# Layer norm with its first half's tiles set closer together, and three output tiles opened k by k behind it

## The chip, the core and the metric

The kernel runs on one core of a Trainium2 chip. The core has TensorE (PE in the rows, with its weight loads as PEld), VectorE (DVE), ScalarE (ACT), GpSimd (POOL) and SyncE (SP). Each engine runs its own list of instructions in order; semaphores make one engine wait for another. The metric is the device time of one execution in microseconds, as a median over runs.

## The reference

Two layers of a decoder trunk, applied to a prompt of 512 tokens and to 8 samples of 8 tokens, 576 columns in all. What matters here is the tail of each layer and what follows it:

```python
x = layer_norm(DEEPNORM_ALPHA * x + merged @ w_out, ln1_g, ln1_b)
hdn = jnp.square(jax.nn.relu(x @ w_up))
x = layer_norm(DEEPNORM_ALPHA * x + hdn @ w_down, ln2_g, ln2_b)
```

`merged` comes from three gated branches (a short convolution, a retention and a cross-attention), all of which start from `proj = x @ w_in`. So each layer norm but the last is followed at once by a product that reads its result: `x @ w_up` behind the first norm of a layer, the next layer's `x @ w_in` behind the second. All is float32.

## The kernel before

**Layout.** Activations are kept transposed: 1024 features are 8 tiles (k = 0 to 7) of 128 partitions, with the 576 columns along the free axis, in two halves of 288. A value x is held as two rounded parts, `x_hi` and `x_lo`. An output tile of 128 features is a sum over 8 k of three matmuls for each half (hi by hi, lo by hi, hi by lo), so 24 matmuls of 128x288 for each half, into one of the four banks of `gp` (bank j for tile j of a four).

**Weights.** SyncE loads weights into `stage`; POOL splits each tile's weights into `w_hi` (line 368, one instruction) and `w_lo` (line 371, four), in a ring of four slots. A slot is split anew once PE has finished the tile that used it (`tile_done`), and PE waits for `split_done` before it uses it.

**Banks.** PE may write a bank when it has been emptied. For that there are two counters, `pair_free[0]` for banks 0 and 1 and `pair_free[1]` for banks 2 and 3; PE waits for a value that counts every tile of the pair so far.

**The tail of a layer.** `closing_four` (line 472) makes the last four tiles of the product before a norm, all four for the first half of the columns, then for the second. VectorE adds them to the residual `r` (`add_half(h, k)`, line 1627, for k = 4 to 7; for h = 1 it adds one to `pair_free[j // 2]`, j = k - 4). It keeps the running sum and the running sum of squares (`half_sums`, `half_square`); ScalarE makes the squares. PE averages both over the partitions (`norm_stats`, line 513, four pairs of matmuls at line 500).

**The norm.** For each half: `variance`, a square root on ScalarE (`root_of`), `inverse` (a reciprocal, line 1660), then for each k `centre` (line 1663), `scale` (line 1666), ScalarE's `high` (line 1203, which writes `x_hi`) and `low` (line 1672, which writes `x_lo` and raises `x_ready[h]`). `normal(h, k)` is `centre` of k+1, `scale` of k and `low` of k-1. While VectorE does the first half, the second half's sums are still being made, by instructions that stand between the `normal`s in VectorE's list (lines 1728 to 1748) and between the `high`s in ScalarE's (lines 1205 to 1232).

**The product behind it.** `four_a` (line 439) opens the first four tiles on the first half: tiles 0 and 1 k by k, as each `x_ready[0]` comes, with the second half's `norm_stats` after k = 3; then tiles 2 and 3. `four_b` (line 455) does the same on the second half, where a bank must first be emptied of the first half's result by ScalarE: `start_next(j)` is one relu (line 1237) behind the first norm, and three copies that turn the rotary halves (lines 926 to 928) behind the second. Such an opening stands at four places: at the start of the program (on the input), behind the first norm of either layer, and behind the second norm of the first layer. The very last norm has no product behind it. Inside `may_start_a` the wait for the banks is:

```python
pe.wait_ge(pair_free[j // 2], l * (TILES // 2) + t // 2 + 1)
```

Of the kernel before, what the change touches and what calls it, by code (L numbers as in the profile page):

```python
# [33 lines left out]
KT = D // P  # L34
# [71 lines left out]
def layers(nc, xT, memT, kT_cache, v_cache, conv_state, ret_state, w_in, w_conv_out, w_ret_out,  # L106
# [132 lines left out]
    tile_done = sem("tile_done")  # L239
# [16 lines left out]
    half_done = sem("half_done")  # L256
# [134 lines left out]
    def _(pe):  # L391
# [35 lines left out]
        def half_rows(j, half, hi, lo, ks):  # L427

            for k in ks:
                for n, (w, x) in enumerate(((w_hi, hi), (w_hi, lo), (w_lo, hi))):  # L430
                    last = mm(gp[:, j, 0:HALF], w[:, j, k * P:(k + 1) * P], x(k, half), start=(k == n == 0),  # L431
                              stop=(k == KT - 1 and n == 2))
            return last

        def may_start_a(l, t, j):
            pe.wait_ge(split_done, l * TILES + t + j + 1 + RING)
            pe.wait_ge(pair_free[j // 2], l * (TILES // 2) + t // 2 + 1)

        def four_a(l, t, ks_between):

            for j in range(2):
                may_start_a(l, t, j)
            for k in range(KT):
                pe.wait_ge(x_ready[0], x_count(l, t) + k + 1)
                for j in range(2):
                    last = half_rows(j, 0, *X, [k])
                    if k == KT - 1:
                        last.then_inc(half_done, 1)
                if k == KT // 2 - 1:
                    ks_between()  # L450
            for j in (2, 3):
                may_start_a(l, t, j)
                half_rows(j, 0, *X, range(KT)).then_inc(half_done, 1)

        def four_b(l, t, bank_free):

            for j in range(2):
                pe.wait_ge(bank_free, l * 4 + j + 1)
            for k in range(KT):
                pe.wait_ge(x_ready[1], x_count(l, t) + k + 1)  # L460
                for j in range(2):
                    last = half_rows(j, 1, *X, [k])
                    if k == KT - 1:
                        last.then_inc(tile_done, 1)
            for j in (2, 3):
                pe.wait_ge(bank_free, l * 4 + j + 1)
                half_rows(j, 1, *X, range(KT)).then_inc(tile_done, 1)

        def x_count(l, t):
            return l * 16 + (8 if t >= T_FF else 0)  # L470
# [21 lines left out]
        X = (tiles_of(x_hi), tiles_of(x_lo))  # L492
# [43 lines left out]
        for l in range(DEPTH):  # L536
# [185 lines left out]
            for i in range(4):  # L722
                t = T_KV + i
# [184 lines left out]
    def _(act):  # L908
# [14 lines left out]
        for l in range(DEPTH):  # L923
# [237 lines left out]
            def norm(x, start_next):  # L1161
# [16 lines left out]
                def square(h, k):  # L1178
                    if h == 0:
                        act.wait_ge(added_a, n * 4 + k - 4 + 1)  # L1180
                    else:
                        act.wait_ge(pair_free[(k - 4) // 2],
                                    l * (TILES // 2) + (T_WO + 4, TILES - 4)[x] // 2 + 1 + k % 2 + 1)
                    if k < 6:
                        act.wait_ge(sq_added, n * 3 + k - 2)
                    else:
                        act.wait_ge(half_sq_added[h], n * 3 + k - 5)
                    act_fn(sq[:, k % 2, COLS[h]], r[:, k, COLS[h]], ACT.Square).then_inc(half_sq[h], 1)
# [5 lines left out]
                def root_of(h):  # L1194
                    act.wait_ge(lvar_in, n * 2 + h + 1)
                    act_fn(var[:, COLS[h]], var[:, COLS[h]], ACT.Sqrt).then_inc(lstd_in, 1)
# [11 lines left out]
                square(0, 7)  # L1208
                mean_square(0)
                root_of(0)  # L1210
                square(1, 4)
                high(0, 0)
                square(1, 5)
                high(0, 1)
                square(1, 6)
                high(0, 2)
                high(0, 3)
                square(1, 7)
                for k in range(4, KT):
                    high(0, k)  # L1220
                mean_square(1)
                root_of(1)
                start_next(0)
                start_next(1)
                for k in range(3):
                    high(1, k)
                start_next(2)
                for k in range(3, 5):
                    high(1, k)
                start_next(3)  # L1230
                for k in range(5, KT):
                    high(1, k)

            def relu_first_half(j):
# [37 lines left out]
    def _(dve):  # L1272
# [26 lines left out]
        for l in range(DEPTH):  # L1299
# [302 lines left out]
            def norm(x, ahead):  # L1602
# [123 lines left out]
                half_square(0, 6)  # L1726
                add_half(0, 7)
                variance(0)
                add_half(1, 4)
                half_sums(1, 4)  # L1730
                inverse(0)
                centre(0, 0)
                normal(0, 0)
                add_half(1, 5)
                half_square(1, 4)
                half_sums(1, 5)
                normal(0, 1)
                add_half(1, 6)
                half_square(1, 5)
                half_sums(1, 6)  # L1740
                normal(0, 2)
                half_square(1, 6)
                normal(0, 3)
                add_half(1, 7)
                for k in range(4, KT):
                    normal(0, k)
                finished(0)
                variance(1)
                inverse(1)
                centre(1, 0)  # L1750
                for k in range(KT):
# [132 lines left out]
```

## Time and profile before

| | |
|---|---|
| time, median of 3 runs | 2241.53 us (2239.97 to 2242.13) |
| the profiled execution's own time | 2223.44 us |
| its span, first to last instruction | 2221.6 us |
| mean granted TensorE clock | 0.992 of full speed |
| PE busy | 2161.7 us, 97% |
| POOL busy | 1398.9 us, 63% |
| DVE busy | 962.5 us, 43% |
| ACT busy | 332.3 us, 15% |

PE is busy nearly all of the span, so what is left to gain or to lose lies in the few places where PE waits. Those are found in the view of the waits, and the timeline at such a place shows which engine was late and why. Matmuls overlap, so the distance between two starts, not the length of one, is what a matmul takes: 0.13 us at full clock.

### The profile page before, as it was taken

To read this page: it belongs to the slowest core of one execution; us is meant where nothing else is said; L and a number is where in the kernel's file an instruction comes from. 1 tells how busy PE (TensorE), PEld (TensorE's weight loads), DVE (VectorE), ACT (ScalarE), POOL (GpSimd) and SP (SyncE) were. 2 spreads that over 40 slices of the span, in tenths; PEclk is the share of its full clock that TensorE was granted. 3 is DMA by queue.
4 is the path that set the end of the run, shared out by engine and by line. 5 is a ranking of instruction groups with operands and counts; after the bars stand their busy time and mean duration, and the time that the engine had idled before them with its cause. 6 is when DMAs were issued, how large, how long until landed. Compare 5 with 4: busy or idle time off the path is not lost.

```text
span 2221.6 us, 39895 instructions
## 1 busy us (share of the span) xinstructions
PE 2161.7 (97%) x16468; PEld 2116.2 (95%) x16468; DVE 962.5 (43%) x1450; ACT 332.3 (15%) x584; POOL 1398.9 (63%) x1620
## 2 busy tenths in 40 slices
PE   6999999999999999999999999999999999999997
PEld 6998999999998999999999989999999989999996
DVE  6236500443368622324691562005424793324147
ACT  2122101032013100000141220010410221000002
POOL 5743558655684967767666446776456757767672
PEclk9999999999999999999999999999999999999998
DMA  4323524234321223222223153242352212222221
GB/s 159 112 76 97 169 77 134 84 105 133 115 95 58 96 76 96 76 91 80 72 63 104 58 171 114 95 125 73 106 172 78 94 58 95 77 95 76 95 76 43
DMA packets 199794, 214.96 MB, mean 97 GB/s; under 512 B 5233, under 2 KB 192625, under 8 KB 199537
## 3 DMA queue, kind: packets, MB, share of 16 engines
q1 hardware_dynamic: 168832, 170.14, 24.3%
q10 hardware_dynamic: 30832, 42.90, 5.8%
q8 instruction: 105, 1.72, 0.3%
q14 instruction: 25, 0.20, 0.0%
HBM read 199.06 MB, written 13.97 MB: 96 GB/s over the span
## 4 chain that ended last, share of the span: by engine, by line
PE 90%; DVE 6%; POOL 2%; issue 1%; ACT 0%; DMA 0%; POOLq 0%; ACTq 0%; SPq 0%; DVEq 0%
PE gp L405 64%; PE gp L421 7%; PE gp L431 7%; PE qb L500 6%; PE gp L556 5%; POOL w_lo L371 1%; PE qb L531 1%; DVE r L1663 1%; DVE r L1757 1%; DVE r L1666 1%; DVE x_lo L1672 1%; POOL w_hi L368 1%; PE gp L741 1%; DVE dacc L1619 0%; DVE qb L1660 0%
## 5 line engine op out<-in xcount | busy, mean ns | idle before, releaser
L371 POOL TENSOR_TENSOR w_lo<-stage,w_hi 128x256 fp32r<-128x256 f32 x1280 | 1043.0, 845 | 28.0
L368 POOL TENSOR_SCALAR w_hi<-stage 128x1024 fp32r<-128x1024 f32 (+1 forms) x336 | 358.4, 1067 | 755.1 <-PE gp L405 447.0
L405 PE MATMUL gp<-x_hi,w_hi 128*128 128x288 f32 x2176 | 465.7, 296 | 2.7 <-ACTq L955 1.7
L405 PE MATMUL gp<-x_hi,w_lo 128*128 128x288 f32 x2176 | 462.5, 294 | 0.0
L405 PE MATMUL gp<-x_lo,w_hi 128*128 128x288 f32 x2176 | 462.2, 294 | 0.0
L405 PEld LDWEIGHTS gp<-x_hi,w_hi 128*128 128x128 f32 x2176 | 348.7, 188 | 6.2 <-issue 4.5
L405 PEld LDWEIGHTS gp<-x_lo,w_hi 128*128 128x128 f32 x2176 | 348.6, 188 | 0.0
L405 PEld LDWEIGHTS gp<-x_hi,w_lo 128*128 128x128 f32 x2176 | 348.5, 188 | 0.0
L405 PE MATMUL gp<-b_hi,w_hi 128*128 128x288 f32 x1408 | 301.4, 296 | 0.0
L405 PE MATMUL gp<-b_hi,w_lo 128*128 128x288 f32 x1408 | 298.3, 293 | 0.0
L405 PE MATMUL gp<-b_lo,w_hi 128*128 128x288 f32 x1408 | 298.1, 293 | 0.0
L405 PEld LDWEIGHTS gp<-b_hi,w_hi 128*128 128x128 f32 x1408 | 225.2, 188 | 3.5 <-issue 3.1
L405 PEld LDWEIGHTS gp<-b_lo,w_hi 128*128 128x128 f32 x1408 | 224.9, 188 | 0.0
L405 PEld LDWEIGHTS gp<-b_hi,w_lo 128*128 128x128 f32 x1408 | 224.8, 188 | 0.0
L1771 DVE TENSOR_TENSOR relu<-relu 128x576 f32<-128x576 f32 (+1 forms) x72 | 76.5, 1063 | 170.2 <-ACT relu L1252 170.2
L1790 DVE TENSOR_TENSOR r<-r,gp 128x576 f32<-128x576 f32 x48 | 36.2, 754 | 244.5 <-PE gp L405 244.5
L1252 ACT ACTIVATE relu<-gp 128x576 f32<-128x576 f32 x56 | 36.6, 653 | 597.4 <-PE gp L405 584.6
L431 PE MATMUL gp<-x_hi,w_hi 128*128 128x288 f32 x256 | 80.6, 315 | 34.0 <-POOL w_lo L371 19.9
L556 PE MATMUL gp<-w_lo,x_hi 128*128 128x256 f32 x320 | 90.6, 283 | 0.0
L556 PE MATMUL gp<-w_hi,x_hi 128*128 128x256 f32 x320 | 90.6, 283 | 0.0
L556 PE MATMUL gp<-w_hi,x_lo 128*128 128x256 f32 x320 | 90.6, 283 | 0.0
L920 ACT ACTIVATE gate<-gp,vec 128x576 f32<-128x576 f32 x48 | 35.6, 742 | 354.4 <-PE gp L405 302.7
(225 smaller groups left out, 3081.1 us busy)
## 6 DMA issues: line engine op xcount, KB each, us to landing
stage<-in_w_in SPq DMA_DIRECT2D x64, 1024.0 KB, 5.6
stage<-in_w_up SPq DMA_DIRECT2D x32, 1024.0 KB, 5.4
stage<-in_w_down SPq DMA_DIRECT2D x32, 1024.0 KB, 5.1
stage<-in_w_ret_out SPq DMA_DIRECT2D x8, 1024.0 KB, 5.1
stage<-in_w_mem_kv SPq DMA_DIRECT2D x8, 1024.0 KB, 5.1
stage<-in_w_out SPq DMA_DIRECT2D x8, 1024.0 KB, 5.1
s_in_c<-in_ret_state ACTq DMA_DIRECT2D x8, 512.0 KB, 4.8
out_ret_sample<-s_in_c ACTq DMA_DIRECT2D x8, 512.0 KB, 3.8
```

Of the source, the lines that this page charges most:

```text
L368: nc.gpsimd.tensor_scalar(hi, raw, 1.0, 1.0, ALU.mult, ALU.mult).then_inc(hi_done, 1)
L371: ins = nc.gpsimd.tensor_tensor(lo[:, k:k + 2, :], raw[:, k:k + 2, :], hi[:, k:k + 2, :].bitcast(F32), ALU.subtract)
L405: last = mm(gp[:, 2 * (i % 2) + half, 0:HALF], w[:, i % 4, k * P:(k + 1) * P], x(k, half), start=(n == 0), stop=(n == 3 * nk - 1))
L421: last = mm(gp[:, 2 * i + half, 0:HALF], w[:, t % 4, k * P:(k + 1) * P], x[:, k, half * HALF:(half + 1) * HALF], start=(k == n == 0), stop ...
L431: last = mm(gp[:, j, 0:HALF], w[:, j, k * P:(k + 1) * P], x(k, half), start=(k == n == 0), stop=(k == KT - 1 and n == 2))
L500: return mm(out, lhsT, rhs, start=start, stop=stop, **({"skip_group_check": True} if shared else {}))
L531: return nc.tensor.transpose(out, in_, ident[0:p, 0:p])
L556: last = mm(out, x[:, k, first:first + P], w[:, i:i + 2, k * P:(k + 1) * P], start=(n == 0), stop=(n == 3 * KT - 1))
L920: ins = act_fn(halves(gate[:, i, :]), pair(i % 2), ACT.Sigmoid, bias=vcol(V_BG + br * KT + tile))
L1252: act_fn(halves(relu[:, i % 2, :]), pair(i % 2), ACT.Relu).then_inc(relu_in, 1)
L1771: glink(vec_.tensor_tensor(t, t, t, ALU.mult))
L1790: vec_.tensor_tensor(halves(r[:, m, :]), halves(r[:, m, :]), pair(m % 2), ALU.add).then_inc(pair_free[m % 2], 1)
```

## The change

It has three parts. In `four_a` and `four_b` the tiles done k by k are 0, 1 and 2, and tile 3 follows alone. In VectorE's list the steps of the second half's sums stand in other places among the first half's `normal`s, with `variance(1)` now before `normal(0, 6)`. In ScalarE's list the `square`s and `high`s are set accordingly, the last two `high`s of the first half come after `root_of(1)`, and `start_next(0)`, `(1)` and `(2)` come before the second half's first `high`. No instruction is added or taken away on any engine. The moved steps issue no DMA.

```diff
@@ -438,33 +438,31 @@
 
         def four_a(l, t, ks_between):
 
-            for j in range(2):
+            for j in range(3):
                 may_start_a(l, t, j)
             for k in range(KT):
                 pe.wait_ge(x_ready[0], x_count(l, t) + k + 1)
-                for j in range(2):
+                for j in range(3):
                     last = half_rows(j, 0, *X, [k])
                     if k == KT - 1:
                         last.then_inc(half_done, 1)
                 if k == KT // 2 - 1:
                     ks_between()
-            for j in (2, 3):
-                may_start_a(l, t, j)
-                half_rows(j, 0, *X, range(KT)).then_inc(half_done, 1)
+            may_start_a(l, t, 3)
+            half_rows(3, 0, *X, range(KT)).then_inc(half_done, 1)
 
         def four_b(l, t, bank_free):
 
-            for j in range(2):
+            for j in range(3):
                 pe.wait_ge(bank_free, l * 4 + j + 1)
             for k in range(KT):
                 pe.wait_ge(x_ready[1], x_count(l, t) + k + 1)
-                for j in range(2):
+                for j in range(3):
                     last = half_rows(j, 1, *X, [k])
                     if k == KT - 1:
                         last.then_inc(tile_done, 1)
-            for j in (2, 3):
-                pe.wait_ge(bank_free, l * 4 + j + 1)
-                half_rows(j, 1, *X, range(KT)).then_inc(tile_done, 1)
+            pe.wait_ge(bank_free, l * 4 + 4)
+            half_rows(3, 1, *X, range(KT)).then_inc(tile_done, 1)
 
         def x_count(l, t):
             return l * 16 + (8 if t >= T_FF else 0)
@@ -1208,27 +1206,26 @@
                 square(0, 7)
                 mean_square(0)
                 root_of(0)
+                high(0, 0)
                 square(1, 4)
-                high(0, 0)
                 square(1, 5)
                 high(0, 1)
+                high(0, 2)
                 square(1, 6)
-                high(0, 2)
                 high(0, 3)
+                high(0, 4)
                 square(1, 7)
-                for k in range(4, KT):
-                    high(0, k)
+                high(0, 5)
                 mean_square(1)
                 root_of(1)
-                start_next(0)
-                start_next(1)
-                for k in range(3):
-                    high(1, k)
-                start_next(2)
-                for k in range(3, 5):
+                high(0, 6)
+                high(0, 7)
+                for j in range(3):
+                    start_next(j)
+                for k in range(4):
                     high(1, k)
                 start_next(3)
-                for k in range(5, KT):
+                for k in range(4, KT):
                     high(1, k)
 
             def relu_first_half(j):
@@ -1726,26 +1723,28 @@
                 half_square(0, 6)
                 add_half(0, 7)
                 variance(0)
-                add_half(1, 4)
-                half_sums(1, 4)
                 inverse(0)
                 centre(0, 0)
                 normal(0, 0)
+                add_half(1, 4)
                 add_half(1, 5)
+                normal(0, 1)
+                add_half(1, 6)
+                normal(0, 2)
+                half_sums(1, 4)
                 half_square(1, 4)
                 half_sums(1, 5)
-                normal(0, 1)
-                add_half(1, 6)
+                normal(0, 3)
                 half_square(1, 5)
                 half_sums(1, 6)
-                normal(0, 2)
                 half_square(1, 6)
-                normal(0, 3)
+                normal(0, 4)
                 add_half(1, 7)
-                for k in range(4, KT):
-                    normal(0, k)
+                normal(0, 5)
+                variance(1)
+                normal(0, 6)
+                normal(0, 7)
                 finished(0)
-                variance(1)
                 inverse(1)
                 centre(1, 0)
                 for k in range(KT):
```

In the rows below the changed kernel's line numbers are up to three lower than those of the kernel before; each row's operands tell which step it is. PE's list at the first opening of the program (the same stands at the three others), kernel before with -, changed kernel with +; `pair_free0` and `pair_free1` are the two counters of the banks:

```order
 L390 UNCONDITIONAL_BRANCH [waits barrier_Pool_Activation_PE_DVE_SP_release]
-L431 MATMUL gp<-x_hi,w_hi 128x288 [waits pair_free0,split_done,x_ready0]
+L431 MATMUL gp<-x_hi,w_hi 128x288 [waits split_done,pair_free0,pair_free1,x_ready0]
+L431 MATMUL gp<-x_lo,w_hi 128x288
+L431 MATMUL gp<-x_hi,w_lo 128x288
+L431 MATMUL gp<-x_hi,w_hi 128x288
 L431 MATMUL gp<-x_lo,w_hi 128x288
 L431 MATMUL gp<-x_hi,w_lo 128x288
```

The first matmul of an opening waits for `pair_free1` as well, and nine matmuls instead of six stand before the next wait for x.

VectorE's list behind the first norm of the first layer, kernel before, around the emptying of the last bank (`r<-r,gp`, which waits for `tile_done`), with `dacc` and `sqacc` the sum and the sum of squares:

```order
L1648 TENSOR_TENSOR sqacc<-sqacc,sq 128x288 [waits half_sq1]
L1663 TENSOR_TENSOR r<-r,qb 128x288 [waits half_sq_added1]
L1666 SCALAR_TENSOR_TENSOR r<-r,vec,qb 128x288 [waits dve_step]
L1672 SCALAR_TENSOR_TENSOR x_lo<-r,vec,x_hi 128x288 [waits xh_in0]
L1636 TENSOR_TENSOR r<-r,gp 128x288 [waits tile_done]
L1663 TENSOR_TENSOR r<-r,qb 128x288 [waits pair_free1]
L1666 SCALAR_TENSOR_TENSOR r<-r,vec,qb 128x288 [waits dve_step]
L1672 SCALAR_TENSOR_TENSOR x_lo<-r,vec,x_hi 128x288 [waits xh_in0]
L1663 TENSOR_TENSOR r<-r,qb 128x288
L1666 SCALAR_TENSOR_TENSOR r<-r,vec,qb 128x288 [waits dve_step]
L1672 SCALAR_TENSOR_TENSOR x_lo<-r,vec,x_hi 128x288 [waits xh_in0]
L1663 TENSOR_TENSOR r<-r,qb 128x288
```

The changed kernel around the same step:

```order
L1645 TENSOR_TENSOR sqacc<-sqacc,sq 128x288 [waits half_sq1]
L1616 TENSOR_TENSOR dacc<-dacc,r 128x288 [waits half_sq_added1]
L1645 TENSOR_TENSOR sqacc<-sqacc,sq 128x288 [waits half_sq1]
L1660 TENSOR_TENSOR r<-r,qb 128x288 [waits half_sq_added1]
L1663 SCALAR_TENSOR_TENSOR r<-r,vec,qb 128x288 [waits dve_step]
L1669 SCALAR_TENSOR_TENSOR x_lo<-r,vec,x_hi 128x288 [waits xh_in0]
L1633 TENSOR_TENSOR r<-r,gp 128x288 [waits tile_done]
L1660 TENSOR_TENSOR r<-r,qb 128x288 [waits pair_free1]
L1663 SCALAR_TENSOR_TENSOR r<-r,vec,qb 128x288 [waits dve_step]
L1669 SCALAR_TENSOR_TENSOR x_lo<-r,vec,x_hi 128x288 [waits xh_in0]
L1652 SCALAR_TENSOR_TENSOR var<-qb,shift 128x288 [waits side_full3,mean_sq_in]
L1660 TENSOR_TENSOR r<-r,qb 128x288
```

The emptying of the last bank now stands one k later, behind the `x_lo` of k = 3 instead of k = 2, and the second half's variance stands four instructions after it instead of behind the last `x_lo`. The emptying of bank 0 and the first addition to `dacc`, which stood ahead of the reciprocal, now stand behind it too.

## Rows read from the trace of the kernel before

**Rows 1.** The page, its first line.

```profile
span 2221.6 us, 39895 instructions
```

**Rows 2.** Waits of PE: line <- releaser: us in total, times, longest.

```profile
PE gp L431 <- POOL w_lo L371: 19.9, 1, 19.9
PE gp L431 <- DVE x_lo L1672: 14.1, 9, 2.4
```

**Rows 3.** Timeline at 694 us, PE: start, us, instruction [idle before <- releaser].

```profile
694.25 0.29 PE L431 MATMUL gp<-x_hi,w_hi 128*128 128x288 f32 x1
700.51 0.61 PE L431 MATMUL gp<-x_hi,w_hi 128*128 128x288 f32 x1 [1.86 <-DVE x_lo L1672]
704.40 1.11 PE L500 MATMUL qb<-dacc,table_sb 128*128 128x288 f32 x2
...
729.08 0.42 PE L405 MATMUL gp<-x_hi,w_hi 128*128 128x288 f32 x2
```

**Rows 4.** Timeline at 676 to 721 us, DVE.

```profile
676.39 0.46 DVE L1619 TENSOR_TENSOR dacc<-dacc,r 128x288 f32<-128x288 f32 x1
...
685.34 1.12 DVE L1619 TENSOR_TENSOR dacc<-dacc,r 128x288 f32<-128x288 f32 x1
...
686.50 1.96 DVE L1660 RECIPROCAL qb<-var 128x288 f32<-128x288 f32 x1
...
700.38 0.44 DVE L1636 TENSOR_TENSOR r<-r,gp 128x288 f32<-128x288 f32 x1
...
701.77 0.97 DVE L1672 SCALAR_TENSOR_TENSOR x_lo<-r,vec,x_hi 128x288 fp32r<-128x288 f32 x1
...
708.42 1.96 DVE L1660 RECIPROCAL qb<-var 128x288 f32<-128x288 f32 x1 [0.51 <-ACT var L1196]
...
720.99 0.52 DVE L1672 SCALAR_TENSOR_TENSOR x_lo<-r,vec,x_hi 128x288 fp32r<-128x288 f32 x1 [0.18 <-ACT x_hi L1203]
```

**Rows 5.** Timeline at 683 us, ACT.

```profile
683.85 0.44 ACT L1196 ACTIVATE var<-var 128x288 f32<-128x288 f32 x1 [0.67 <-DVE var L1655]
```

**Rows 6.** Timeline at 694 and 722 us, POOL.

```profile
694.82 3.29 POOL L371 TENSOR_TENSOR w_lo<-stage,w_hi 128x256 fp32r<-128x256 f32 x4
...
722.73 1.25 POOL L368 TENSOR_SCALAR w_hi<-stage 128x1024 fp32r<-128x1024 f32 x1 [20.31 <-PE gp L431]
724.07 3.32 POOL L371 TENSOR_TENSOR w_lo<-stage,w_hi 128x256 fp32r<-128x256 f32 x4
```

**Rows 7.** Timeline of the first 50 us, PE, then POOL.

```profile
19.89 0.58 PE L431 MATMUL gp<-x_hi,w_hi 128*128 128x288 f32 x1 [19.89 <-POOL w_lo L371]
...
25.79 0.42 PE L431 MATMUL gp<-x_hi,w_hi 128*128 128x288 f32 x1
...
48.20 0.42 PE L405 MATMUL gp<-x_hi,w_hi 128*128 128x288 f32 x2
...
20.98 3.31 POOL L371 TENSOR_TENSOR w_lo<-stage,w_hi 128x256 fp32r<-128x256 f32 x4
...
41.86 1.05 POOL L368 TENSOR_SCALAR w_hi<-stage 128x1024 fp32r<-128x1024 f32 x1 [13.17 <-PE gp L431]
43.00 3.67 POOL L371 TENSOR_TENSOR w_lo<-stage,w_hi 128x256 fp32r<-128x256 f32 x4
```

**Rows 8.** Timeline at 1121 to 1157 us, DVE, ACT, PE.

```profile
1120.97 1.96 DVE L1660 RECIPROCAL qb<-var 128x288 f32<-128x288 f32 x1 [0.51 <-ACT var L1196]
...
1134.06 0.52 DVE L1672 SCALAR_TENSOR_TENSOR x_lo<-r,vec,x_hi 128x288 fp32r<-128x288 f32 x1 [0.18 <-ACT x_hi L1203]
...
1122.68 0.41 ACT L926 ACTIVATE rot<-gp 128x288 f32<-128x288 f32 x1 [1.75 <-PE gp L431]
...
1156.66 0.51 PE L405 MATMUL gp<-x_hi,w_hi 128*128 128x288 f32 x2 [1.67 <-ACTq L955]
```

**Rows 9.** Timeline at 2208 us, DVE.

```profile
2208.47 0.46 DVE L1655 SCALAR_TENSOR_TENSOR var<-qb,shift 128x288 f32<-128x288 f32 x1 [0.90 <-ACT shift L1192]
2209.43 1.96 DVE L1660 RECIPROCAL qb<-var 128x288 f32<-128x288 f32 x1 [0.51 <-ACT var L1196]
```


## Prediction

> **What bounds the kernel now.** The page and the waits of PE come first. Of the span of 2221.6 us [rows 1] PE waits at few places [rows 2]: 19.9 us at the start, for the split weights of its first two tiles, and 14.1 us in nine pieces for `x_lo`. Those nine are three at each of the three openings behind a norm. The timelines there show a pattern that repeats with the same distances, so the one at 694 us stands for all three. PE opens at 694.25, stops three times, and reaches the second half's statistics at 704.40, where matmuls are 0.24 apart instead of 0.13 [rows 3]: the granted clock fell from 2.4 to 1.2 GHz while PE stood idle in pieces. The next four's first product starts at 729.08. VectorE sets this pace: reciprocal at 686.50, last bank emptied at 700.38, second reciprocal at 708.42, last `x_lo` at 720.99 [rows 4]. POOL splits the next weights in the same stretch, and while it does VectorE's adds of two SBUF operands take up to 1.12 us instead of 0.46 [rows 4].
>
> **Part 1: what the third tile waits for.** Tile 2 lies in bank 2, and its wait on `pair_free[1]` counts banks 2 and 3 together, so it holds until `add_half(1, 7)` has emptied bank 3. That wait now stands before the first matmul of the opening; tiles 0 and 1 are queued behind it on PE, though their banks have long been empty. Before, the same wait stood after both of them.
>
> **Part 2: when bank 3 is emptied now.** The root of the first half ends at 683.85 + 0.44 = 684.29 [rows 5], and the reciprocal now follows at once, 2.2 us earlier than 686.50. From there to `add_half(1, 7)` VectorE took 13.9 us (686.50 to 700.38). Into that stretch come: the emptying of bank 0 (0.46), its sum (1.12, at 685.34) and one more k of centre, scale and low (about 1.9: from 700.38 + 0.44 to 701.77 + 0.97). And VectorE now gets to `add_half(1, 6)` too early: tile 2 of the closing four is done 24 matmuls before 694.25, at 691.1, while the reciprocal and eight instructions of 0.5 end at 690.3; idle 0.9. Sum: 700.38 - 2.2 + 0.5 + 1.1 + 1.9 + 0.9 = 702.6. Neighbouring instructions overlap by some 0.1, so I take 702.3. PE opens at 702.8, not 694.25. That is 8.5 us without a matmul, where before the three stops came to 4.7. By then `x_lo` of k = 0 to 3 are there, so none of them is waited for; but none was worked on either.
>
> How long the sums take is the open price. All ten instructions of two SBUF operands in the stretch could run at about 0.46, 0.35 less each in the mean: then PE opens 3.4 earlier. All could take 1.12: some 2 later. I keep to the mixture that the trace shows, since POOL's splits last until after 702 there (its third ends at 694.82 + 3.29 = 698.1 [rows 6], and a fourth follows).
>
> The Trainium skill gives a float32 `tensor_tensor` (N + 151) / 0.96 ns (VectorE: DVE Perf Modes, section on SBUF-source ops and their fixed extra latency): 457 ns for 288 columns, an estimate by that page. The trace agrees with POOL idle (0.46) and not beside POOL's splits (up to 1.12); by the page alone the sum below would be 16.8, which is rival 3.
>
> **Part 3: from the opening to the next four.** Terms at 694 us:
> - k = 0 to 3 of three tiles: 36 matmuls of 0.132, 4.75. The clock is down after such a pause. At the program's start 24 matmuls took 5.9 us (19.89 to 25.79 [rows 7]), 2.7 more than at full clock; in the stops at 700 us some 1.9 was lost. I take 2.2. So 709.75.
> - From the statistics to the second reciprocal it took 4.0 us (704.40 to 708.42), 0.8 of it by the low clock and ScalarE's queue; now six instructions (centre, two scales, three lows) stand between `variance(1)` and that reciprocal, 3.1 us, 0.5 of which lay idle for the root. So 3.2 + 2.6 = 5.8, and the reciprocal is at 715.55: 7.1 later.
> - PE meanwhile: statistics 1.9, k = 4 1.2, then it waits about 1.2 for `x_lo` of k = 5, which stands behind `variance(1)`; k = 5 to 7 3.6, tile 3 3.2. Second half from 720.85.
> - The second half's `x_lo` come 7.1 later, the last at 728.6; nine matmuls for each k take 1.2 us, so k = 7 ends at about 730.5.
> - `tile_done` of tile 0, which starts POOL's next split, now comes when tile 3 alone is left (3.2 us) instead of two tiles (6.4). One split takes 4.66 (722.73 to 724.07 + 3.32 [rows 6]); it starts at about 730.1, ends at 734.75, PE goes on at 735.0. Before: 729.08. Price 5.9, at 694 us and the same at 1790 us.
>
> The Trainium skill (TensorE: Matmul & The Clock Gate, section "What's actually happening") says that the low clock is the default and that activity lifts it. By that each of the three openings would begin as the program does, with 2.7 lost instead of 2.2: 1.5 more in the sum.
>
> **Behind the second norm of the first layer** (1107 us) the reciprocal also comes 7.1 later. There `start_next` is three copies of 0.41 (at 1122.68 [rows 8]); three of these now stand before the second half's first `high`: 3.8 us from about 1129.5, so `x_hi` of k = 0 comes at 1133.8 and VectorE's chain loses another 1.2. VectorE then turns the rotary halves without a gap, and PE already waited for that chain at 1156.66 [rows 8]; so the whole delay of the last `x_lo` (1134.06 before), 8.3, is passed on to PE.
>
> **The program's start.** The third tile's split ends at 20.98 + 3.31 = 24.29 [rows 7], and PE, at 19.89 before, now opens 0.2 after it: 4.6 later. POOL's next split began 22.0 us after the opening (41.86); 21 more matmuls (2.8) now stand before tile 0's last: 24.5 + 22.0 + 2.8 = 49.3. It takes 4.8 (41.86 to 43.00 + 3.67), so the next product starts at 54.25 instead of 48.20. Price 6.05, the tiles' order included. Nothing between this and 694 us waits for anything but PE, so nothing absorbs it.
>
> **The end.** The last norm has no product behind it. `variance(1)` waits there for PE and ScalarE at 2208.47 [rows 9] and I leave it there, the earlier reciprocal being used up by the inserted steps; but between it and the reciprocal (2209.43) now stand a centre and two scales, 1.4 us instead of 0.5. Price 0.9.
>
> **Sum.** 6.05 + 5.9 + 8.3 + 5.9 + 0.9 = 27.0 us. The profiled execution took 2223.44 us in all for its span of 2221.6; it would take 2250.5. The median of the runs stands 18 us above that execution, and I add the same 27.0 to it: 2268.5 us, 1.2% slower.
>
> **Rivals.**
> 1. *The intended gain.* If bank 3 did not decide, PE would open at 694.25 with nine matmuls for each k and the stops would shrink. At most the 4.7 of stops and 1.9 of clock vanish three times (19.8), less 4.6 at the start and 0.9 at the end: 14 us faster, 2227. It decides from the point where `add_half(1, 7)` ends before about 695. Against it: the list names `pair_free1` on the first matmul, and VectorE cannot empty bank 3 before 694.4, with all of VectorE's list from 686.50 on in front. 3%.
> 2. *Gains and losses cancel* (2241.5): needs an opening near 698, with the start's loss made up. Nothing in the rows gives that. 2%.
> 3. *Shorter sums.* VectorE runs at 0.46 beside POOL: 3.4 less at each of the three openings, 27.0 - 10.2 = 16.8, 2258. For it: VectorE's list in the stretch is another one. Against: POOL's splits still cover it. 12%. The Trainium skill's figure for the add, given above, leads to this time.
> 4. *More low clock, longer sums.* Openings 2 us later and 0.5 us more at the low clock each: 27.0 + 7.5 = 34.5, 2276. 10%.
>
> My forecast has 73%. Range 2258 to 2277, from rival 3 to rival 4. A difference of 0.2%, 4.5 us, is about what a measurement can tell from none. Slower by more than that 0.95, within it 0.02, faster 0.03.
>
> **What will show it.** In the changed trace PE's first matmul behind each norm should wait once, 8 to 9 us, released by VectorE's emptying of bank 3 and not by `x_lo`; at the start it should wait until about 24.5 for POOL. There should be a wait of about 1 us for k = 5, a new wait of 1 to 2 us for POOL at the second product of each opening, except at 1107 us, where the wait for ScalarE's copies grows. If PE opens at 694, parts 1 and 2 are wrong; if it opens at 699, the size of the sums is.

## The result, and the profile after

The changed kernel takes 2269.39 us (median of four runs, 2268.00 to 2269.87); the kernel before took 2241.68 beside it (four runs, 2239.97 to 2242.13). The ratio is 1.0132, 95% interval 1.0111 to 1.0154: 27.7 us slower, against 27.0 forecast. The profiled execution took 2269.71 us. Against the profiled execution of before (2223.44) that is 46.3, so 19 us of the difference of the two traces need a reason of their own; they get one below.

First PE's waits in the changed kernel (line waited for: us in total, times, longest):

```profile
PE gp L431 <- DVE r L1633: 26.4, 3, 8.9
PE gp L431 <- POOL w_lo L371: 23.6, 1, 23.6
...
PE gp L405 <- POOL w_lo L371: 3.9, 4, 1.1
PE gp L431 <- DVE x_lo L1669: 3.5, 4, 1.1
...
PE gp L405 <- ACTq L953: 1.3, 1, 1.3
```

The 14.1 us in nine pieces for `x_lo` [rows 2] are 3.5 in four. In their place stand three waits of up to 8.9 for the emptying of bank 3 and four of about 1 for POOL's split. The opening behind the first norm, on PE:

```profile
709.65 0.58 PE L431 MATMUL gp<-x_hi,w_hi 128*128 128x288 f32 x1 [8.76 <-DVE r L1633]
...
716.82 0.65 PE L498 MATMUL qb<-dacc,table_sb 128*128 128x288 f32 x2
...
720.89 0.40 PE L431 MATMUL gp<-x_hi,w_hi 128*128 128x288 f32 x1 [0.78 <-DVE x_lo L1669]
...
742.01 0.53 PE L405 MATMUL gp<-x_hi,w_hi 128*128 128x288 f32 x2 [0.88 <-POOL w_lo L371]
```

and on VectorE:

```profile
690.79 1.96 DVE L1657 RECIPROCAL qb<-var 128x288 f32<-128x288 f32 x1 [0.51 <-ACT var L1194]
...
708.96 0.44 DVE L1633 TENSOR_TENSOR r<-r,gp 128x288 f32<-128x288 f32 x1
...
719.04 0.46 DVE L1652 SCALAR_TENSOR_TENSOR var<-qb,shift 128x288 f32<-128x288 f32 x1 [8.18 <-PE qb L498]
...
722.46 1.96 DVE L1657 RECIPROCAL qb<-var 128x288 f32<-128x288 f32 x1
```

The chain can be read in these eight rows. VectorE empties bank 3 at 708.96, 18.2 after the first reciprocal (13.9 before [rows 4]); only then does PE begin; so its statistics come late, and VectorE stands 8.18 us at `variance(1)` for them. The second reciprocal is 31.7 after the first; before it was 21.9 [rows 4].

To compare kernels I cut the span at events that all have. An opening reaches from the last matmul ahead of the closing four to the first of the next four's product (line 405), or, behind the second norm, to the first of the products at line 556. The start reaches from POOL's first `w_lo` to the first of these. Longer than in the profile of before, in us:

| kernel | start | 694 us | 1107 us | 1790 us | end | sum | layers at the slower pace |
|---|---|---|---|---|---|---|---|
| forecast | 6.05 | 5.9 | 8.3 | 5.9 | 0.9 | 27.0 | |
| changed | 6.06 | 6.46 | 7.14 | 6.35 | 0.84 | 26.9 | both |
| pe_only | 6.47 | 2.74 | 3.30 | 1.78 | 0.00 | 14.3 | both |
| order_only | -1.35 | 2.92 | 4.08 | 4.33 | 0.84 | 10.8 | second |
| own_bank | 5.05 | 0.49 | 1.88 | 1.58 | 0.84 | 9.8 | both |
| start_two | -0.60 | 6.20 | 7.02 | 6.19 | 0.85 | 19.7 | both |
| second_two | 3.27 | 7.71 | 7.97 | 7.32 | 1.37 | 27.6 | first |
| b_second_three | -1.08 | 2.23 | 0.73 | 1.56 | 0.00 | 3.4 | both |
| order_late_var | -1.16 | 1.53 | 3.42 | 2.46 | 1.12 | 7.4 | second |
| b_early_inverse | -0.92 | -2.15 | -3.28 | -2.13 | -0.36 | -8.8 | both |

Seven profiles have the start of the kernel before; in the six besides its own it is 0.6 to 1.4 shorter, so about 1 us of "start" is scatter. The rows show where it lies: behind the program's first opening the matmuls stay 0.24 us apart, instead of 0.13, for 6.1 us in the profile of before and for 3.0 to 4.5 us in those six.

**Where the other 19 us are.** In 100 us of the MLP (the two products behind the first norm), PE busy throughout and granted its full clock, the profile of before shows 772 matmuls (us, PE busy, count, PEclk, DMA share, GB/s):

```profile
760.00:860.00 100.00, 100.00 (x772) 1.00 0.27 85
...
1880.00:1980.00 100.00, 100.00 (x772) 1.00 0.26 85
```

and the changed kernel 752:

```profile
775.00:875.00 100.00, 100.00 (x752) 1.00 0.27 85
...
1900.00:2000.00 100.00, 100.00 (x752) 1.00 0.27 86
```

A matmul every 0.1300 us, or every 0.1333. From the product behind the first norm to the next closing four a layer takes 350.5 us at the one pace, 359.3 at the other: 8.8 for each layer. (The rest, 2.9 us less the 1.0 by which POOL began earlier, is a stretch at a lower granted clock in the mixers, the part of a layer ahead of its first norm (granted 0.51 of full speed at 356.4 to 359.9 us in the changed kernel, 1.00 all over 340 to 358 us in that of before), 1.4 us in each layer; eight of the twelve profiles of this study have it in one layer or both, whatever was changed.) So each run of before lies on one of three levels, about 2222, 2231 and 2240, by how many of its two layers have the slower pace. The runs of before that the prediction and the result rest on were all on the highest, its profiled execution on the lowest.

### The profile page after: what moved, and what is told of

It is laid out like the page before. It is cut to its first block, busy times and chain, and to the rows that moved or that the text cites. A ratio compares the mean times of both kernels' runs of the same rounds, so it can differ in the third digit from the quotient of the medians.

```text
span 2267.9 us, 39895 instructions
## 1 busy us (share of the span) xinstructions
PE 2184.3 (96%) x16468; PEld 2137.9 (94%) x16468; DVE 961.0 (42%) x1450; ACT 332.4 (15%) x584; POOL 1398.5 (62%) x1620
## 4 chain that ended last, share of the span: by engine, by line
PE 90%; DVE 5%; POOL 3%; issue 1%; ACT 0%; DMA 0%; POOLq 0%; ACTq 0%; SPq 0%; DVEq 0%
PE gp L405 63%; PE gp L431 7%; PE gp L421 7%; PE qb L498 6%; PE gp L554 5%; POOL w_lo L371 2%; PE qb L529 1%; POOL w_hi L368 1%; PE gp L739 1%; DVE r L1756 1%; DVE r L1663 1%; DVE r L1660 1%; DVE dacc L1616 0%; DVE sqacc L1645 0%; DVE x_lo L1669 0%
## 5 line engine op out<-in xcount | busy, mean ns | idle before, releaser
L405 PEld LDWEIGHTS gp<-x_hi,w_hi 128*128 128x128 f32 x2176 | 350.7, 189 | 10.7 <-POOL w_lo L371 4.9
L431 PEld LDWEIGHTS gp<-x_hi,w_hi 128*128 128x128 f32 x256 | 52.0, 203 | 56.5 <-POOL w_lo L371 50.6
```

What stands on the lines that cost most here:

```text
L405: last = mm(gp[:, 2 * (i % 2) + half, 0:HALF], w[:, i % 4, k * P:(k + 1) * P], x(k, half), start=(n == 0), stop=(n == 3 * nk - 1))
```

## The experiments

**The parts apart.** First, tile 2 waits for its own bank alone:

```diff
             for j in range(3):
-                may_start_a(l, t, j)
+                may_start_a(l, t, j, own=1 if j == 2 and (l or t == T_FF) else 0)
...
-            pe.wait_ge(pair_free[j // 2], l * (TILES // 2) + t // 2 + 1)
+            pe.wait_ge(pair_free[j // 2], l * (TILES // 2) + t // 2 + 1 - own)
```

> The changed kernel, but tile 2 of the opening waits on pair_free[1] for its own bank alone (a count one lower, which add_half(1, 6) raises), not for banks 2 and 3 together. Theory (the shared count holds the whole opening): PE opens right behind the closing four, some 8.7 us earlier, in place of the wait of 8.76 us there are stops for x_lo; the second half's statistics start some 6 us earlier, VectorE's idle time of 8.2 us before variance(1) shrinks to 1 to 2, and each of the three openings gets back 5 to 6.6 us: 2251 us (2248 to 2255). Rival (VectorE's pace of x_lo decides; whichever wait PE stands in, it stands as long): PE opens earlier, but loses the same time in pieces for x_lo, the statistics come less than 1.5 us earlier: 2265 to 2270.

2251.06 us (2249.48 to 2252.78, six runs), as the theory has it: the three openings together cost 4.0 us instead of 20.0, so the wait for bank 3 was worth 16 us. (The sum falls by 17; the other 1 is the scatter of the start, which own_bank leaves as it is.) But PE did not open right behind the closing four (697.8):

```profile
701.60 0.37 PE L431 MATMUL gp<-x_hi,w_hi 128*128 128x288 f32 x1 [3.61 <-DVE x_lo L1669]
```

The row names `x_lo`, but that of k = 0, all that this matmul needs, was there by 694. What ends then is POOL's third split:

```profile
696.62 1.25 POOL L368 TENSOR_SCALAR w_hi<-stage 128x1024 fp32r<-128x1024 f32 x1
697.95 3.29 POOL L371 TENSOR_TENSOR w_lo<-stage,w_hi 128x256 fp32r<-128x256 f32 x4
```

At 701.24; PE follows 0.36 later, as it follows 0.37 after the third split at the program's start (19.96 + 3.26, then 23.59). So a second gate for the third tile lay behind the first: its weight slot, the third of the four that POOL splits one after the other. That this gate held PE is read from these times; no run moved the split.

The order alone (order_only: the changed kernel with `four_a` and `four_b` of before), and the third tile alone (pe_only: the kernel before with the changed `four_a` and `four_b`):

```diff
         def four_a(l, t, ks_between):
-            for j in range(3):
+            for j in range(2):
                 may_start_a(l, t, j)
```

```diff
         def four_a(l, t, ks_between):
-            for j in range(2):
+            for j in range(3):
                 may_start_a(l, t, j)
```

> Only the new order on VectorE and ScalarE; the openings are on two output tiles as before. Theory (the loss comes from the two parts together, by bank 3 being waited for first): the opening's first matmul waits for nothing, the statistics stand near 703.5 in the time of the kernel before, VectorE idles about 1 us at variance(1) and its second reciprocal is 0.7 later than before; 0.7 at two openings, 1.9 behind the second norm of the first layer (three copies of ScalarE in front), 0.9 at the end, nothing at the start: 4.2 us in all, 2246 (2242 to 2249). Rival (the order itself is what costs: the second reciprocal is late because six instructions of the first half stand before it): 7 at each opening, 2262 or more.

> Only the opening on three output tiles; VectorE's and ScalarE's order as before. Theory: PE opens when add_half(1, 7) has emptied bank 3, at 701.0 in the time of the kernel before, so it waits 6.5 to 7 us; statistics at 708, second reciprocal 2.8 later than before; the three tiles of the second half give back 1.1 at two openings: 1.7 twice, 2.8 behind the second norm of the first layer, 6.05 at the start, nothing at the end: 12.3, 2254 us (2251 to 2258). Rival (the third tile harms nothing but the start, as the bank is empty soon enough): 2248. Second rival (the third tile is the whole loss, the order none of it): 2265 to 2270.

pe_only: 2257.41 (2255.30 to 2258.93), 18 above the highest level of before in that set (2239.2, mean of four), where 12.3 were expected. The openings cost 1.8 to 3.3 (1.7 to 2.8 expected), and the wait is 6.1; of the rest, about 1 is the scatter of the start and, in its profile, 1.7 the lower clock in the mixers (described above):

```profile
PE gp L431 <- POOL w_lo L371: 23.2, 1, 23.2
PE gp L431 <- DVE r L1634: 18.2, 3, 6.1
```

order_only: the median of 2244.25 seems to meet the forecast, but only because its twelve runs lie on three levels; level by level it is 14 to 15 us above before (2237.0 against 2222.1 on the lowest), and each opening costs 2.9 to 4.3 instead of 0.7 to 1.9. Neither theory had that. Nor is either part the whole: their openings add up to 5.7, 7.4 and 6.1, close to the changed kernel's 6.5, 7.1 and 6.4. But the third tile is no loss in itself. Behind the norms own_bank is order_only with a third tile that waits for its own bank, and its openings cost 2.4, 2.2 and 2.8 us less. What costs is the gate in front of the third tile.

The start on two tiles as before, in `four_a` and likewise in `four_b`:

```diff
+            m = 3 if l or t == T_FF else 2
-            for j in range(3):
+            for j in range(m):
                 may_start_a(l, t, j)
```

> The changed kernel, but the opening at the program's start is on two output tiles as before; behind the norms on three. Theory: the 6.05 us of the start come back whole, as nothing until the first norm waits for anything but PE: 2263.4 us (2262 to 2265). Rival (the start's delay is taken up later, by a transfer or by POOL's splits which wait for PE anyway): 2268 to 2270, and the first norm at the same time as in the changed kernel.

2261.80 (2260.69 to 2262.72), a little under the forecast: the start comes back whole (6.06 to -0.60), the openings stay. Nothing takes it up later.

**Why the order alone costs.** `variance(1)` behind all first-half steps again:

```diff
                 normal(0, 5)
-                variance(1)
                 normal(0, 6)
                 normal(0, 7)
                 finished(0)
+                variance(1)
...
```

> Only the new order on VectorE and ScalarE, two-tile openings, but variance(1) goes back behind all of the first half's normal steps (on ScalarE mean_square(1) and root_of(1) go back behind high(0, 7)). The order alone made the way from the closing four to the next product longer by 2.9, 4.1 and 4.3 us at the three openings. Theory: at variance(1) VectorE stood 2.7 us for the second half's statistics and then had 2.6 us of first-half steps left to do before the second reciprocal; with variance(1) behind them they fill that wait, so the second reciprocal comes 1.5 to 2.5 us earlier at each norm and the three openings cost 0.5 to 2.5 each: 5 to 7 us less in all. Rival (the later emptying of bank 3 and the stops for x_lo are what costs): the reciprocal moves by under 0.7, the time by under 2 us.

The second reciprocal came 2.3, 1.5 and 2.6 us earlier, and VectorE no longer waits there:

```profile
706.05 0.45 DVE L1654 SCALAR_TENSOR_TENSOR var<-qb,shift 128x288 f32<-128x288 f32 x1
707.01 1.96 DVE L1659 RECIPROCAL qb<-var 128x288 f32<-128x288 f32 x1 [0.51 <-ACT var L1196]
```

Level by level it is 3 to 4.5 us below order_only (2233.0 against 2237.0 on the lowest), not 5 to 7. At 694 us the second reciprocal is then as early as before, and 1.5 are still lost behind it. The same trace shows where. ScalarE's three relus stand ahead of the second half's first `high`; the third of them waits 2.75 us for the first half of tile 2, which an opening on two tiles makes late; and VectorE's first `x_lo` of the second half waits for that `high`:

```profile
712.27 0.41 ACT L1236 ACTIVATE relu<-gp 128x288 f32<-128x288 f32 x1 [2.75 <-PE gp L431]
```

```profile
713.14 0.52 DVE L1671 SCALAR_TENSOR_TENSOR x_lo<-r,vec,x_hi 128x288 fp32r<-128x288 f32 x1 [1.72 <-ACT x_hi L1203]
```

In the kernel before this `x_lo` (712.73) waits for nothing. So at this opening the rest of the order's cost lies, by these rows, in ScalarE's list. A kernel with the relus back in their old places was not run.

**The pace.** Two kernels change whether PE stops for POOL just before the product, by the number of tiles that `four_b` opens. second_two is the changed kernel with `four_b` as before, so that there is no stop; b_second_three is the kernel before with the changed `four_b` behind the norms, so that there is one:

```diff
         def four_b(l, t, bank_free):
...
-                for j in range(3):
+                for j in range(2):
                     last = half_rows(j, 1, *X, [k])
...
```

```diff
         def four_b(l, t, bank_free):
...
+            m = 3 if l or t == T_FF else 2
-            for j in range(2):
+            for j in range(m):
                 pe.wait_ge(bank_free, l * 4 + j + 1)
...
```

> The changed kernel, but only the first half's rows are opened on three output tiles; the second half's go on two, as before. So tile 0 is done earlier, and the product behind the opening does not stop for POOL's split. The stretch from that product to the next norm took 350.5 us in both layers of the profile before and 359.3 in both layers of the changed one (matmuls 0.1300 or 0.1333 apart at the same granted clock). Theory (a product that starts from a standing PE falls into the slow pace; one that follows without a stop takes either): without the stop some of the layers run at 350.5, so the runs spread over 2251, 2260 and 2269 us. Rival (the three-tile opening itself, or the place in time, sets the slow pace): every run near 2267 to 2270, both layers at 359.3. The waits themselves give and take: 1.4 us less at the start, up to 0.8 more at each opening.

> The kernel before, but behind the norms (not at the start) the second half's rows are opened on three tiles; first half and VectorE's order as before. Tile 0 is done later, so that POOL's split of the next four ends after PE has finished. Theory of the stop: PE stands 0 to 1 us before the next product in both layers, and where it stands, the stretch to the next norm takes 359.3 us every time: no run under 2236, median 2238 to 2242. Rival (two tiles in the first half keep the fast pace possible): runs spread from 2221 to 2241 as those of the kernel before.

Both as the theory of the stop says. second_two: 2250.50, 2259.61, 2260.18 and 2269.33, the three levels, and its profile has one layer at each pace. (Its openings cost 0.8 to 1.3 more than the changed kernel's, where at most 0.8 was expected, and its start 2.8 less instead of 1.4.) b_second_three: ten runs, all from 2240.39 to 2243.61, none on a lower level, while before beside it had nine of 19 runs there. All 35 runs of the six kernels with that stop (changed, own_bank, pe_only, start_two, b_second_three, after_cut144) are on one level for each kernel, within 3.7 us, and the profile of each has both layers at the slower pace. With the stop the slower pace came every time. The stop and the three-tile `four_b` come together in all six, so these runs do not tell which of the two does it. Without a stop either pace comes, and the traces show where it is settled. order_only has both; its windows:

```profile
775.00:875.00 100.00, 100.00 (x771) 1.00 0.27 85
1900.00:2000.00 100.00, 100.00 (x752) 1.00 0.27 85
```

and its change from line 431 to line 405, in the first layer and in the second:

```profile
731.24 0.29 PE L431 MATMUL gp<-x_lo,w_hi 128*128 128x288 f32 x1
731.37 0.30 PE L431 MATMUL gp<-x_hi,w_lo 128*128 128x288 f32 x1
731.51 0.42 PE L405 MATMUL gp<-x_hi,w_hi 128*128 128x288 f32 x2
731.76 0.42 PE L405 MATMUL gp<-x_lo,w_hi 128*128 128x288 f32 x2
...
1835.43 0.29 PE L431 MATMUL gp<-x_lo,w_hi 128*128 128x288 f32 x1
1835.57 0.29 PE L431 MATMUL gp<-x_hi,w_lo 128*128 128x288 f32 x1
1835.70 0.42 PE L405 MATMUL gp<-x_hi,w_hi 128*128 128x288 f32 x2
1835.96 0.43 PE L405 MATMUL gp<-x_lo,w_hi 128*128 128x288 f32 x2
```

Along line 431 the distances repeat in fours (0.133, 0.136, 0.132, 0.132). In the first layer the product enters right behind the long one, its first two matmuls start 0.126 apart (so the first pair starts 0.25 ahead of the second in the rows, not 0.26), and it keeps 0.130 for 350 us. In the second it enters two matmuls further on in that pattern and runs at 0.133. In the twelve profiles ten layers have neither a stop nor a cut in them. The five at the faster pace all begin with a distance of 0.125 or 0.126, the five at the slower one with 0.130 to 0.133. Can one odd matmul at the beginning change it? Once in the kernel before, once in the changed one:

```diff
...
                     for half in range(2):
-                        last = mm(gp[:, 2 * (i % 2) + half, 0:HALF], w[:, i % 4, k * P:(k + 1) * P],
-                                  x(k, half), start=(n == 0), stop=(n == 3 * nk - 1))
+                        cuts = (0, 144, HALF) if split_first and n == 1 and half == 0 else (0, HALF)
+                        for a, e in zip(cuts, cuts[1:]):
+                            last = mm(gp[:, 2 * (i % 2) + half, a:e], w[:, i % 4, k * P:(k + 1) * P],
+                                      x(k, half)[:, a:e], start=(n == 0), stop=(n == 3 * nk - 1))
...
-                    product(l, g * 16 + T_FF + i, g * 8 + (T_FF + i) // 2, i, *X)
+                    product(l, g * 16 + T_FF + i, g * 8 + (T_FF + i) // 2, i, *X, split_first=first and i == 4)
```

> The kernel before, but of the first product behind each first norm the third matmul (288 columns) is issued as two of 144. In the kernel before that product follows the opening without a stop, and its stretch takes 350.5 us in some layers and 359.3 in others. Theory (the alignment at which the product enters decides between the two paces): the cut changes the alignment, so that the share of fast layers changes clearly: nearly all (2222 us) or nearly none (2240 us). Rival (two matmuls more or less don't matter, the pace is settled before or after them): the same mixture as the kernel before, 2222, 2231 and 2240 us.

> The changed kernel, but of the first product behind each first norm one matmul, the third (of 288 columns), is issued as two of 144. Theory (the pace of the whole stretch is a pattern in which PE and its weight loads have locked, set by how it begins): one odd-sized matmul at the beginning can move it into the other pattern; the stretch takes 350.5 us in both layers and the kernel 2252 us, as every run begins alike. If the pattern always falls back to the slow one after a stop: 2269.5, no change (the cut itself costs under 0.1 us). Rival (the pace has to do with what other engines do at that time): no change either, but then with stretches between 350 and 359.

In the kernel before it does: twelve runs of 12 from 2238.28 to 2243.46, none lower, where 16 of 23 runs of before in that set were lower. Its second layer even entered at the 0.25 us of the faster pace, and lost it at the cut:

```profile
1834.39 0.42 PE L407 MATMUL gp<-x_hi,w_hi 128*128 128x288 f32 x2
1834.64 0.52 PE L407 MATMUL gp<-x_lo,w_hi 128*128 128x144 f32 x3
1835.00 0.42 PE L407 MATMUL gp<-x_hi,w_lo 128*128 128x288 f32 x2
```

In the changed kernel it does nothing: 2268.97 (2267.50 to 2270.12), 359.4 us in both layers. So a disturbance can end the faster pace, and none here began it. That the alignment at entry decides is argued from the first distances, which go with the pace in all ten layers; no experiment set the alignment. What in PE the two patterns are stays open.

**The part of the change that is worth having.** In every kernel with the new order the first reciprocal is 1.8 to 2.2 us earlier at the three openings. This does that alone, in the kernel before:

```diff
+                inverse(0)
                 add_half(1, 4)
                 half_sums(1, 4)
-                inverse(0)
```

> The kernel before, with one step moved: the first half's reciprocal stands ahead of add_half(1, 4) and its sum instead of behind them. VectorE then uses the 1.04 us in which it stood for the first of the closing four's second rows, and loses the 0.5 us until the root is there: everything behind it in the norm, the second reciprocal too, comes 0.5 to 0.6 us earlier. Theory: 0.5 us less at each of three openings and at most that at the end, 1.5 to 2 us less at equal pace of the products; no more than the medians' scatter shows. Rival (the sum that now runs later meets POOL's split and takes 1.1 to 1.3 us instead of 1.1, and PE's statistics set the second reciprocal anyway): no difference, below 0.3 at each opening. The stretches behind the first norms take 350.5 or 359.3 us as in the kernel before.

It gained four times what I expected: 2.15, 3.28 and 2.13 us at the openings, 0.36 at the end. Its levels are 2213.9, 2222.8 and 2232.1 (one, three and eight of 12 runs), each 7 to 9 us below those of before. So at equal pace of the layers it beats both kernels; with the levels mixed the ratio to before is 0.9974 (0.9950 to 0.9998). The medians (2230.91 and 2231.12) show nothing, because fewer of its layers had the faster pace, 5 of 24 against 18 of 46 in the kernel before beside it. Whether that is chance or the edit's doing is not shown. VectorE in its trace:

```profile
682.07 1.96 DVE L1660 RECIPROCAL qb<-var 128x288 f32<-128x288 f32 x1 [0.51 <-ACT var L1196]
684.07 0.45 DVE L1636 TENSOR_TENSOR r<-r,gp 128x288 f32<-128x288 f32 x1
684.55 0.49 DVE L1619 TENSOR_TENSOR dacc<-dacc,r 128x288 f32<-128x288 f32 x1
...
703.05 0.46 DVE L1655 SCALAR_TENSOR_TENSOR var<-qb,shift 128x288 f32<-128x288 f32 x1 [0.48 <-PE qb L500]
704.02 1.96 DVE L1660 RECIPROCAL qb<-var 128x288 f32<-128x288 f32 x1 [0.51 <-ACT var L1196]
```

From the reciprocal to `variance(1)` are 20.98 us, as before (686.50 to 707.45), though an emptying and a sum are now inside: the sum takes 0.49 instead of 1.12 [rows 4], though POOL splits at that time too (its `w_lo` from 683.99 to 687.01), and other sums and `x_lo` steps there fell too. PE's stops fell from 4.7 us to 2.8, and the lower clock shrank with them. At 694 us the granted clock is 0.50 (1.2 GHz) for 3.4 us (698.5 to 701.9) instead of 6.8 (698.5 to 705.3 in the kernel before). At 1107 us, where the gain is largest, it is 1.00 throughout (1090 to 1140), and the kernel before has 0.50 from 1111.5 to 1118.3. PE at 694 us:

```profile
693.48 0.40 PE L431 MATMUL gp<-x_hi,w_hi 128*128 128x288 f32 x1 [0.47 <-DVE x_lo L1672]
...
695.98 0.40 PE L431 MATMUL gp<-x_hi,w_hi 128*128 128x288 f32 x1 [1.44 <-DVE x_lo L1672]
...
697.89 0.40 PE L431 MATMUL gp<-x_hi,w_hi 128*128 128x288 f32 x1 [0.85 <-DVE x_lo L1672]
```

## Why the prediction came out right, and where it was wrong

- **Bank 3 holds the whole opening: right.** Forecast: PE opens 8.5 us later. Measured: 8.9, 8.9 and 9.0 at the three openings, released by line 1633, and own_bank takes 16 us of the openings' cost back.
- **Second reciprocal 7.1 later, opening 5.9: right, a little small.** Measured 7.6 and 6.46 at 694 us, 7.9 and 6.35 at 1790. The wait for k = 5 (0.78, against 1.2) and the one for POOL at the second product (0.88 at both, against 1 to 2) are there. The low clock cost about what was put down for it: 36 matmuls took 7.17 us (709.65 to 716.82) instead of 4.75, with a granted clock of 0.50 from 704.6 to 714.85, so 2.4 against 2.2.
- **1107 us: the price of the copies was right, the end was not.** ScalarE's nine copies of 0.41 now stand in front and `x_lo` waits for them:

```profile
1154.79 0.40 ACT L926 ACTIVATE rot<-gp 64x288 f32<-64x288 f32 x1
1155.22 0.96 ACT L1201 ACTIVATE x_hi<-r,vec 128x288 fp32r<-128x288 f32 x2
```

```profile
1155.79 0.52 DVE L1669 SCALAR_TENSOR_TENSOR x_lo<-r,vec,x_hi 128x288 fp32r<-128x288 f32 x1 [1.64 <-ACT x_hi L1201]
...
1164.04 0.52 DVE L1669 SCALAR_TENSOR_TENSOR x_lo<-r,vec,x_hi 128x288 fp32r<-128x288 f32 x1 [0.17 <-ACT x_hi L1201]
```

  It waited 0.43 there before, so 1.2 were lost as forecast. The last `x_lo` is 8.2 later (8.3 forecast), but the products at line 556 only 7.14: the step "the whole delay is passed on to PE" failed by 1.1. PE's wait behind that chain did not grow, as was forecast, but fell from 1.67 [rows 8] to 1.32 us. From the last `x_lo` to the end of that wait are 21.5 us instead of 22.6: VectorE's first turns of the rotary halves now ran before POOL's next split (from 1166.44 us), where before they met it (from 1135.70). Before, then changed:

```profile
1135.78 1.28 DVE L1308 TENSOR_TENSOR qT<-rot 128x288 f32<-128x288 f32 x1
1136.98 0.99 DVE L1304 TENSOR_TENSOR rot<-rot,table_sb 128x288 f32<-128x288 f32 x1
```

```profile
1165.76 0.46 DVE L1305 TENSOR_TENSOR qT<-rot 128x288 f32<-128x288 f32 x1
1166.13 0.45 DVE L1301 TENSOR_TENSOR rot<-rot,table_sb 128x288 f32<-128x288 f32 x1
```

  There too PE waited for POOL (1.04 us), which the forecast had left out at this place.
- **Start 6.05 and end 0.9: right** (6.06, 0.84), and start_two shows the start apart. That the start agrees to 0.01 is luck, since it scatters by about 1 us: against the six other profiles with the start of before it cost 6.7 to 7.5.
- **The base was luck.** I added 27.0 to a median that stood 18 us above the profiled execution and did not ask what these 18 were. They were the slower pace in both layers. On the sets of 17, 19 and 23 runs taken later the kernel before has medians of 2230.8, 2238.0 and 2231.1; against these the changed kernel would have come out 31 to 39 us slower, and the same sum added to 2231, the middle level, gives 2258, 11 us under what was measured. Part of its cost is that with its stop for POOL, a wait that I priced at 1 to 2 us, the faster pace, worth 8.8 us a layer, never came.
- **Rival 1 was priced wrongly.** "If bank 3 did not decide, PE would open at 694.25" overlooks POOL's third split, whose row I quoted: 694.82 + 3.29 = 698.1 [rows 6]. own_bank opened there (698.0 in the time of the kernel before).

## What to carry to other kernels

A counter shared by two buffers is waited for at its last user: before work is drawn forward, list every gate of the first instruction (bank, weights, input), each with its time, since removing one shows the next. A step that an idle engine could do at once (here a reciprocal whose input is ready) is worth moving forward alone, here 7 to 9 us at equal pace; steps drawn behind it with a wait in front, as `variance(1)` was, put that wait into a list that still had work to do. Where the median stands off the profiled execution, find that difference in the trace before adding anything to either.

## What the runs showed of the hardware

A chain of equal matmuls has two steady paces at the same granted clock, 0.1300 and 0.1333 us for 288 columns, held for some 2,700 matmuls and visible from the first few. In 59 runs of the kernel before, 46 of 118 layers had the faster one (the sums of the levels: 8 runs with two, 30 with one, 21 with none); of 70 layers begun from a standing PE none had (12 of these read in profiles, the others by the level of their runs).

VectorE's adds of two SBUF operands into the running sums (128x288) took 0.45 to 0.46 us in the 360 cases of the twelve profiles with POOL idle, 0.86 to 0.99 beside one `w_lo` instruction of POOL and 0.81 to 1.30 beside one `w_hi`. In nine cases where one POOL instruction gave place to the next during the add, it took 0.46 to 0.52.
